# Halo attention with keys stationary, and the first two modulation pairs summed by TensorE from turned weights

## What was changed

Opening: two pairs' rows come from a new array `ada_t`, in which 128 x 128 blocks of the adaLN matrix stand with the input channel on the partitions. TensorE multiplies them with silu(c) as one column, 8 blocks a row; VectorE only adds the bias from PSUM. The orders of PE, ACT and DVE around blocks 0 to 2 change, `keep_clock(pY, 14)` goes and `keep_clock(pB, 9)` becomes 6; the squares of the norm get more buffers.

Halo: the keys are the weights and the 4 halo query columns move, so scores stand with keys on partitions, [128, 4, 7]. The maximum is taken per partition, turned, reduced, and spread by a matmul with a diagonal; the sum of exponentials is a matmul with ones. Nothing is turned at the end.

```diff
-                    sp.dma_start(ada_first[0][:, n], ada_pairs[0][:, n])...
+                    sp.dma_start(ada_first[k][:, n], a["ada_t"][2 * k + n])...      # k < MOD_PE = 2
@@ PE, opening
-        keep_clock(pB, 9)
+        def modulation(k):
+            pe.wait_ge(s("cols_ready"), 2)
+            for n in range(2):
+                pe.wait_ge(s(f"row_loaded{KD * n + k}"), 16)
+                for kd in range(KD):
+                    ins = mm(mod_sums[k][:, n:n + 1], ada_first[k][:, n, kd * P:(kd + 1) * P], c_col[:, kd:kd + 1],
+                             start=(kd == 0), stop=(kd == KD - 1))
+            ins.then_inc(s("mod_summed"), 1)
+        modulation(0)
+        keep_clock(pB, 6)
...
                 with_hi(name, k)
-            if k == 1:
-                pe.wait_ge(s("w_split"), 3)
-            if k:
+            if k == 0:
+                modulation(1)
+            if k > 1:
                 split_products(LAGGED, k - 1)
             pe.wait_ge(s("h_ready"), k + 1)
             for name in STARTUP:
                 with_lo(name, k)
-            if k == 0:
-                keep_clock(pY, 14)
+            if k == 1:
+                pe.wait_ge(s("w_split"), 3)
+                split_products(LAGGED, 0)
@@ DVE, opening
-        d(ada(M_SH1, ada_first[0][:, 0, :]))
-        d(ada(M_SC1, ada_first[0][:, 1, :]))
+        def scales_of_sums(k, sums):
+            dve.wait_ge(s("mod_summed"), k + 1)
+            TT(mod[:, k:k + 1], sums[:, 0:1], col("adab", k), ADD)
+            STT(scale1[:, k:k + 1], sums[:, 1:2], sc_b1[:, k:k + 1], col("n1", k), ADD, MUL).then_inc(s("mod_ready"), 1)
         normed(0, 0)
-        scales(0)
+        scales_of_sums(0, pX[:, HALF:HALF + 2])
         normed(0, 1)
         for i in range(2):
             low_part(i, 0, 1)
         normed(1)
         lo(0)
-        modulation(1)
-        for i in range(2):
-            low_part(i, 1, KD)
+        low_part(0, 1, KD)
+        scales_of_sums(1, pY[:, HALF:HALF + 2])
+        low_part(1, 1, KD)
+        normed(2)
+        lo(1)
         low(2)
-        for k in range(1, KD):
+        modulation(2)
+        for k in range(2, KD):
@@ PE, halo
-            for c0, c1 in ((0, HALF), (HALF, HKEYS)):
-                ins = mm(pX[0:2 * HB, c0:c1], d_qh[:], d_k[:, c0:c1], start=True, stop=True)
+            for kb in range(HKB):
+                ins = mm(pX[:, kb * HC:(kb + 1) * HC], d_k[:, kb * P:(kb + 1) * P], d_qh[:], start=True, stop=True)
+        def halo_max(h):
+            pe.wait_ge(s("d_hm_ready"), 3 * h + 1)
+            tr(pX[0:HC, HALF:HALF + P], d_m[:], ident[:])
+        def halo_spread(h):
+            pe.wait_ge(s("d_hm_ready"), 3 * h + 2)
+            mm(pX[:, P:P + HC], ones[0:HC, :], d_diag[:], start=True, stop=True)
+        def halo_total(h):
+            pe.wait_ge(s("d_hp_ready"), h + 1)
+            mm(pX[:, HALF:HALF + HC * HKB], ones[:], flat(d_e[:]), start=True, stop=True)
-        def halo_weights_T(h):
-            for kb in range(HKEYS // P):
-                ins = tr(pX[:, kb * 2 * HB:(kb + 1) * 2 * HB], d_hs[:, kb * P:(kb + 1) * P], ident[0:2 * HB, 0:2 * HB])
...
-                mid = {2: lambda: halo_scores(h - 1), 6: lambda: weights_T(h - 1)}
+                mid = {2: lambda: halo_scores(h - 1), 5: lambda: halo_max(h - 1), 6: lambda: weights_T(h - 1)}
...
-            window(("dk", h), mid=mid | {7: lambda: q_sums(h)})
+            window(("dk", h), mid=mid | {7: last_of_keys})       # halo_spread(h - 1), q_sums(h)
...
-                halo_weights_T(h - 1)
+                halo_total(h - 1)
@@ ACT
-            act_(d_hs[:], d_hs[:], ACT.Exp, scale=SLOPES[h], bias=nmx[0:2 * HB, 2:3], accum_out=rsum[0:2 * HB, 2:3])
+            act_(d_e[:], d_e[:], ACT.Exp, scale=SLOPES[h])
@@ DVE, halo
-            one(v.tensor_tensor_reduce(out=d_hs[:], in0=pX[0:2 * HB, 0:HKEYS], in1=d_Rh[:], ...))
-            TS(nmx[0:2 * HB, 2:3], mx[0:2 * HB, 2:3], -SLOPES[h], None, MUL)
+            one(TT(d_e[:], pX[:, 0:HKB * HC].rearrange("p (k c) -> p c k", c=HC), d_Rh[:], ADD))
+            v.reduce_max(d_m[:], d_e[:], mybir.AxisListType.X)
...
-            TS(d_hs[:], d_hs[:], rinv[0:2 * HB, 2:3], None, MUL)
+            one(v.reduce_max(d_mt[:], pX[0:HC, HALF:HALF + P], mybir.AxisListType.X))
+            TS(d_diag[:], ident[0:HC, 0:HC], d_mt[:], None, MUL)
+        def halo_less_max(h):
+            TT(d_e[:], d_e[:], pX[:, P:P + HC].unsqueeze(2).to_broadcast([P, HC, HKB]), SUB)
+        def halo_weights(h):
+            d(v.memset(d_wT[:, HKB, 0:HALO], 0.0))
+            one(v.reduce_sum(d_z[:], pX[:, HALF:HALF + HC * HKB]...))
+            one(v.reciprocal(d_z[:], d_z[:]))
+            one(TS(d_z[:, HALO:HC], d_z[:, HALO:HC], neg_lam[:], None, MUL))
+            one(TT(d_e[:], d_e[:], d_z[:].unsqueeze(2).to_broadcast([P, HC, HKB]), MUL))
+            TT(d_wT[:, 0:HKB, 0:HALO], d_e[:, 0:HALO, :]..., d_e[:, HALO:HC, :]..., ADD)
```

More of the change, by code:

```diff
@@ L50 @@
 DH, DD = 4, 64
-HB = 32
 HKEYS = T - OWN
+HKB = HKEYS // P
+HC = 2 * HALO
 F = 2816
@@ L88 @@
       ("qg", 1), ("kg", 1), ("conv", 3 * NT_FF), ("convb", NT_FF), ("lre", PAIRS), ("lim", PAIRS),
-      ("ldt", PAIRS), ("lam", 4), ("valid", KD), ("hvalid", HALO)]
+      ("ldt", PAIRS), ("lam", 4), ("c", KD), ("valid", KD), ("hvalid", HALO)]
 V, V_END = {}, 0
@@ L95 @@
 ADA_FIRST = 2 * KD
+MOD_PE = 2
 BRANCHES = (0, 2, 1)
@@ L116 @@
 RAW_GATES = 13
-GATE_HALO, GATE_WT, GATE_HWT, GATE_PV, GATE_OSUM = 2, 6, 7, 10, 12
+GATE_HALO, GATE_HMAX, GATE_HSPREAD, GATE_WT, GATE_HSUM, GATE_PV, GATE_OSUM = 2, 4, 5, 6, 7, 10, 12
 def schedule():
@@ L253, in build @@
     one_col = con.new("one_col", [P, 1])
-    d_qh = nc.alloc_sbuf_tensor_at("d_qh", [P, 2 * HB], F32, offset=BASE + con.at)
+    hl = Region(con.at, con.at + size([P, GLA_HEADS * GLA_DK]))
+    d_qh = hl.new("d_qh", [P, HC])
+    d_Rh = hl.new("d_Rh", [P, HC, HKB])
+    d_e = hl.new("d_e", [P, HC, HKB])
+    d_m = hl.new("d_m", [P, HC])
+    d_z = hl.new("d_z", [P, HC])
+    d_mt = hl.new("d_mt", [HC, 1])
+    d_diag = hl.new("d_diag", [HC, HC])
     gkw = con.new("gkw", [P, GLA_HEADS * GLA_DK])
@@ L259, in build @@
     neg_lam = con.new("neg_lam", [P, 1])
-    half_scale = con.new("half_scale", [2 * HB, 1])
     subg = con.new("subg", [P, 1])
@@ L276, in build @@
     s_BC = con.new("s_BC", [P, 4, PAIRS, S5H])
+    c_col = cols[:, V["c"]:V["c"] + KD]
     l_re, l_im = cols[:, V["lre"]:V["lre"] + PAIRS], cols[:, V["lim"]:V["lim"] + PAIRS]
@@ L307, in build @@
     lr_w = st.new("lr_w", [P, KD, P], F32R)
+    squares = [x_sq[:, k] for k in range(4)] + [n_full[:, 0], n_full[:, 1], x_sq[:, 0], x_sq[:, 1]]
     lr_raw = st.new("lr_raw", [P, KD, GLA_LR])
@@ L355, in build @@
     d_sq = nc.alloc_sbuf_tensor_at("d_sq", [P, T], F32, offset=BASE + df.at)
-    d_hs = nc.alloc_sbuf_tensor_at("d_hs", [2 * HB, HKEYS], F32, offset=BASE + df.at)
     df.at += 4 * T
@@ L362, in build @@
     d_R = df.new("d_R", [P, T])
-    d_Rh = df.new("d_Rh", [2 * HB, HKEYS])
     d_q = df.new("d_q", [P, NQ])
@@ L540, in _ @@
         for k in range(KD):
-            if k == 0:
+            if k < MOD_PE:
                 for n in range(2):
-                    sp.dma_start(ada_first[0][:, n], ada_pairs[0][:, n]).then_inc(s(f"row_loaded{KD * n}"), 16)
+                    sp.dma_start(ada_first[k][:, n], a["ada_t"][2 * k + n]).then_inc(s(f"row_loaded{KD * n + k}"), 16)
             else:
@@ L783, in _ @@
                 pe.wait_ge(s("sq_added"), n + 1 + hf * (n == KD // 2 - 1))
-                ins = mm(pY[:, hf * HALF:(hf + 1) * HALF], ones[:], x_sq[:, 2 * n % 4, hf * HALF:(hf + 1) * HALF],
+                ins = mm(pY[:, hf * HALF:(hf + 1) * HALF], ones[:], squares[2 * n][:, hf * HALF:(hf + 1) * HALF],
                          start=(n == 0), stop=(n == KD // 2 - 1))
@@ L787, in _ @@
                     ins.then_inc(s("ss_summed"), 1)
-            if n < 2:
+            if n == 0:
                 ins.then_inc(s("sum_used"), 1)
-        keep_clock(pB, 9)
+        mod_sums = [pX[:, HALF:HALF + 2], pY[:, HALF:HALF + 2]]
+        def modulation(k):
[8 more added lines that the diff above has]
+        keep_clock(pB, 6)
         def z(i):
@@ L988, in halo_scores @@
             pe.wait_ge(s("d_max"), 2 * h + 2)
-            for c0, c1 in ((0, HALF), (HALF, HKEYS)):
-                ins = mm(pX[0:2 * HB, c0:c1], d_qh[:], d_k[:, c0:c1], start=True, stop=True)
+            for kb in range(HKB):
+                ins = mm(pX[:, kb * HC:(kb + 1) * HC], d_k[:, kb * P:(kb + 1) * P], d_qh[:], start=True, stop=True)
             ins.then_inc(s("d_hscores"), 1)
+        def halo_max(h):
+            pe.wait_ge(s("d_hm_ready"), 3 * h + 1)
+            tr(pX[0:HC, HALF:HALF + P], d_m[:], ident[:]).then_inc(s("d_h_full"), 1)
+        def halo_spread(h):
+            pe.wait_ge(s("d_hm_ready"), 3 * h + 2)
+            mm(pX[:, P:P + HC], ones[0:HC, :], d_diag[:], start=True, stop=True).then_inc(s("d_h_full"), 1)
+        def halo_total(h):
+            pe.wait_ge(s("d_hp_ready"), h + 1)
```

(120 more changed lines are left out.)

## The computation

```python
c_act = silu(c)                                    # (1, 1024)
mod = (c_act @ ada_w + ada_b)[:, None, :]          # 1024 -> 6 * 1024
sh1, sc1, gt1, sh2, sc2, gt2 = split(mod, 6)
h = rms_norm(x, norm1_g) * (1.0 + sc1) + sh1
proj = h @ w_in                                    # all three mixers and the gates
...
def diff_attention(q, k, v, ...):                  # 4 heads, 2 halves of 64, causal, ALiBi
    s = einsum('bqhjd,bkhjd->bhjqk', q_blk, k)
    s = where(dist >= 0, s - slope * dist, -inf)
    p = softmax(s)
    w = p[:, :, 0] - lam * p[:, :, 1]
    return einsum('bhqk,bkhe->bqhe', w, v)
...
x = x + gt1 * (merged @ w_out)
h = rms_norm(x, norm2_g) * (1.0 + sc2) + sh2
x = x + gt2 * conv_gated_mlp(h, ...)               # causal convolution of width 3
```

## Baseline

| what | value |
| --- | --- |
| median of 3 runs | 567.79 us (567.57 to 568.17) |
| the profiled execution | 570.06 us, span 568.2 us |
| PE busy | 550.9 us (97%) |
| DVE busy | 380.7 us (67%) |
| ACT busy | 227.0 us (40%) |
| chain that ended last | PE 79%, DVE 9%, DMA 7%, ACT 1% |
| HBM read | 107.44 MB |

### Its profile

The page is one execution under the profiler, slowest core; times in us unless marked ns, Lnnn a source line. Parts: engine busy times, 40 slices in busy tenths (PEclk is TensorE's granted clock), DMA queues, the critical chain, the costliest instruction groups (busy, mean ns, idle before and its releaser), DMA issues.

```text
span 568.2 us, 9401 instructions; the slowest of 8 cores (561.9 to 568.2 us)
## 1 busy us (share of the span) xinstructions
PE 550.9 (97%) x3664; PEld 470.6 (83%) x3664; DVE 380.7 (67%) x930; ACT 227.0 (40%) x370; POOL 67.2 (12%) x126
## 2 busy tenths in 40 slices
PE   8779999998999999999999999999999999999996
PEld 6457888887888887687777778899999999999884
DVE  5789947997795839788784977853033176555783
ACT  4755523531251125354345442423212354333661
POOL 2000000000021100320011101210100013222200
PEclk9997999999999999999999999999999999999999
DMA  8997242733356463553451136876899999999981
GB/s 231 316 330 230 75 134 89 203 131 112 112 130 194 138 183 90 170 129 111 163 181 48 48 112 195 271 233 208 224 287 313 282 284 329 330 323 328 284 305 37
DMA packets 33150, 112.13 MB, mean 197 GB/s; under 512 B 3729, under 2 KB 6609, under 8 KB 32722
## 3 DMA queue, kind: packets, MB, share of 16 engines
q1 hardware_dynamic: 24562, 87.27, 48.8%
q0 software_dynamic: 6848, 22.71, 13.4%
q10 hardware_dynamic: 1696, 1.55, 1.1%
HBM read 107.44 MB, written 2.90 MB: 194 GB/s over the span
## 4 chain that ended last, share of the span: by engine, by line
PE 79%; DVE 9%; DMA 7%; ACT 1%; issue 1%; SPq 1%; DVEq 0%; ACTq 0%
PE pB L700 19%; PE pA L748 12%; PE pB L748 10%; PE pA L700 7%; PE pX L1147 5%; PE pY L748 4%; DMA ada_place<-in_ada 4%; DMA ada_ring<-in_ada 3%; PE pB L762 2%; PE pA L762 2%; PE pY L700 2%; PE pX L700 2%; DVE ada_ring L1635 1%; PE pX L990 1%; PE pA L834 1%
## 5 line engine op out<-in xcount | busy, mean ns | idle before, releaser
L700 PE MATMUL pB<-h_hi,w_lo 128*128 128x512 f32 x208 | 63.6, 393 | 0.0
L700 PE MATMUL pB<-h_hi,w_hi 128*128 128x512 f32 x176 | 59.4, 419 | 0.0
L700 PE MATMUL pB<-h_lo,w_hi 128*128 128x512 f32 x176 | 55.0, 394 | 0.0
L1635 DVE CUSTOM_DVE_ANT_0 ada_ring<-ada_ring,c_bc 128x1024 f32<-128x1024 f32 x34 | 40.2, 1218 | 14.7 <-DMA ada_ring<-in_ada 14.2
L700 PEld LDWEIGHTS pB<-h_hi,w_lo 128*128 128x128 f32 x208 | 39.2, 189 | 8.7
L748 PE MATMUL pA<-h_q,w_raw 128*128 128x130 f32 x320 | 39.9, 277 | 0.1
L700 PEld LDWEIGHTS pB<-h_hi,w_hi 128*128 128x128 f32 x176 | 31.1, 190 | 10.4 <-issue 5.2
L700 PEld LDWEIGHTS pB<-h_lo,w_hi 128*128 128x128 f32 x176 | 33.3, 189 | 7.4
L748 PEld LDWEIGHTS pA<-h_q,w_raw 128*128 128x128 f32 x320 | 37.5, 190 | 2.1 <-issue 1.6
L636 POOL DMA_DIRECT2D ada_ring<-in_ada x16 | 11.5, 721 | 172.3 <-DVE mod_raw L1635 133.6
L2105 DVE TENSOR_TENSOR down_lo<-down_raw,down_hi 128x1024 fp32r<-128x1024 f32 x22 | 26.5, 1236 | 2.6 <-ACT down_hi L1481 2.5
(11 more groups left out here) (470 smaller groups left out, 1172.6 us busy)
## 6 DMA issues: line engine op xcount, KB each, us to landing
w_raw<-in_w_in SPq DMA_DIRECT2D x52, 512.0 KB, 5.3
w_raw<-in_w_up SPq DMA_DIRECT2D x44, 512.0 KB, 8.6
ada_ring<-in_ada POOLq DMA_DIRECT2D x16, 1024.0 KB, 6.7
down_raw<-in_w_down SPq DMA_DIRECT2D x22, 512.0 KB, 8.5
ada_place<-in_ada SPq DMA_DIRECT2D x6, 1024.0 KB, 24.2
w_raw<-in_w_branch SPq DMA_DIRECT2D x12, 512.0 KB, 6.1
w_raw<-in_w_out SPq DMA_DIRECT2D x8, 512.0 KB, 7.8
xT<-in_x SPq DMA_DIRECT2D x3, 1024.0 KB, 10.1
```

The costliest lines, as they stand in the source:

```text
L700: ins = mm(dst[:, hf * HALF:(hf + 1) * HALF], w[:, k, :], h[:, k, hf * HALF:(hf + 1) * HALF], start=start, stop=stop)
L1635: return v.tensor_tensor_reduce(out=tile, in0=tile, in1=c_bc[:], scale=1.0, scalar=0.0, op0=MUL, op1=ADD, accum_out=mod_raw[:, n:n + 1])
```

## Expected

TensorE, busy 97% of the span, was taken to set the time. From 567.8 us, 4.5 for the opening and 3.0 for the halo left 560.3; predicted 560.5 us, range 557 to 565.

## On the chip

Change in run time: +0.34%.

The changed kernel takes 569.82 us (median of 12; 567.68 for the kernel before, measured beside it). The ratio is 1.0034, 95% interval 1.0023 to 1.0045: slower by about 1.9 us (0.0034 x 567.7) where 7 us less was forecast. In some executions the cores of a die run at a lower granted clock and some per cent longer, so ratios are taken from the others alone, of which the kernel with the new opening alone has four, the one with only the first pair on TensorE six, and the one with 128-column products only two.

A forecast was written before the change was run, and what follows sets the result against it.

The forecast's parts named there:

- the second pair mostly replaces the filler: Opening, TensorE: the second modulation pair's sums mostly take the place of 28 filler matmuls, which last 3.29 us.
- TensorE so reaches block 2 some 4 us earlier: Opening: TensorE was expected at block 2 some 4 us earlier; 4.5 us gained in all, 1 to 6.
- a pair of sums, put at 2.1 us: Opening, TensorE: 32 weight loads with one column each, bounded at 3.8 us and estimated at about 2.1.
- TensorE keeps most of the clock: Opening: most of the granted clock stays, though a new 2 us gap ahead of block 2 may drop it.
- The first pair's sums on TensorE, put at 0.5 to 2 us on the path: Opening: the first modulation pair, summed by TensorE, lies on the path and costs 0.5 to 2 us.
- 3.0 us forecast: Halo attention: 0.9 us less per head, four times, is 3.5 us; about 0.5 is given back.
- round trips: Halo: new trips through VectorE and ScalarE, each in TensorE's order, give back about 0.5 us.
- scores were put at 1.1 us per head: Halo, per head: 14 loads of keys with 4 columns take 0.9 to 1.65 us, estimated 1.1, against 1.72 before.
- three small products, put at 0.4 us: Halo, per head: three small products on TensorE take 0.4 us, where the turns took 0.65 us.
- The rival named in the forecast: Loads cost 0.19 us each: opening 4 us later, halo scores 0.9 us more per head, stalls; 570 us; slower 0.06.

## Review

### Why the prediction was wrong

**The main cause.** Two rows of the adaLN matrix times silu(c) give one modulation pair, the shift and scale of a block of 128 channels. The second pair's sums, moved to TensorE, stand in its order behind block 0's products with h_hi and take 3.6 to 4.5 us, where VectorE, idle by then, did them in 2.4 us as soon as their rows had landed. The kernel before, core 6:

```profile
31.66 1.22 DVE L1635 CUSTOM_DVE_ANT_0 ada_place<-ada_place,c_bc 128x1024 f32<-128x1024 f32 x1 [1.56 <-DMA ada_place<-in_ada]
34.15 0.21 DVE L1650 SCALAR_TENSOR_TENSOR scale<-mod_raw,sc_b,cols 128x1 f32<-128x1 f32 x1
```

Block 1's scale came at 36.7 us in place of 33.6 (median of the cores), and block 2 of the prefix products started on TensorE at 45.9 us in place of 43.7. About half of these 3.1 us is a later start of the sums (32.7 us on TensorE, 31.1 on VectorE), the rest their length. With these sums alone put back on VectorE, and the filler back in their place on TensorE, the opening went from a ratio of 1.0032 to 0.9985 to the kernel before, 2.7 us, and block 2 started 3.1 us earlier.

**The step that failed: that the second pair mostly replaces the filler, and TensorE so reaches block 2 some 4 us earlier.** It was priced as work of TensorE, and the filler's 3.29 us (28 records that only keep TensorE busy) seemed to pay for it. But nothing hung on the filler: behind block 1's first products TensorE had to wait for the residue from VectorE in any case, on all eight cores (2.85 us on core 6), so the filler's 3.29 us were not on the path. Block 1's scale, its rounded part, its residue and then pair 2 on VectorE, on the other hand, all hang on the sums. With half of the second sums left out, the scale came 2.5 us earlier and block 2 too, and the ratio fell to 1.0014. In the changed kernel block 2 came 2.1 us later than before, not 4 earlier.

**The term that was mis-sized: a pair of sums, put at 2.1 us.** At full clock 32 records took 3.63 us, 0.113 us each, and with 128 columns in place of one 3.73 us, 0.117 each; the filler's took 3.29/28 = 0.118. With 64 weight columns and 128 moving ones a record took 0.062 us. So from 1 to 128 moving columns cost nearly nothing here, and the number of weight columns sets the pace. For the 2.1 us the forecast named no row; its one figure near that, 0.062 us a record, is of records that load only 64 weight columns. The Trainium skill, "TensorE: Matmul & The Clock Gate", section "LDWEIGHTS (loading the stationary operand)", gives the time of a load as P/1.2 ns for P weight columns; worked out from that, an estimate for 128 is 107 ns. The traces come near it, at 113.

**That TensorE keeps most of the clock failed too; it is the smaller part of the loss.** In the median core the clock was at half for 6.8 us of the opening, against 3.4 before, and this made the sums and block 0's products later still. The forecast had read the clock from core 6, where it was at half for 6.8 us before the change; the median core had only 3.4 to win back, and two cores nothing. With 128 copies of the column in place of one the clock stayed at 1.00 on all cores until 44 us: scale and block 2 came 1.9 us earlier than with one column, but the last turn of the output only 0.6 us (560.6 us against 561.2). With the second pair on VectorE it came at 558.9. So of the 2.3 us by which the new opening lies behind that kernel, 1.7 were left at full clock.

**What was right in the opening: the order.** The residue of block 1 ahead of pair 2 on VectorE, with every sum left where it was, gave 0.9985 (0.9970 to 1.0000), and the last turn came 1.5 us earlier (557.9 against 559.5). The first pair's sums on TensorE, put at 0.5 to 2 us on the path, did end about 1.8 us later (scale of block 0 at 27.7 us in place of 25.8), and block 0's products started 2.7 us later (29.7 against 27.0). With the order and these sums together the ratio was 0.9985 as well, and block 2 started at 43.5 us against 42.6 with the order alone, so these sums bought nothing. In the changed kernel their lateness also pushes the second pair's sums back, which stand behind block 0's products; no run has the second pair on TensorE without the first, so how much of the loss comes this way is not shown.

**Halo: 3.0 us forecast (3.5 less 0.5 for round trips), some 0.4 us found.** The scores were put at 1.1 us per head with the keys as weights; the 14 records take 1.73 us against 1.72 for the four wide ones before. It is the same mis-sized record, with 128 weight columns. The three small products, put at 0.4 us, show 1.06 us of busy time per head, partly under their neighbours, against 0.65 for the turns that they replace. From the first attention scores of the first head to the last turn of the output the profiled core took 331.05 us (230.34 to 561.39) against 331.46 (231.06 to 562.52). From the first halo scores on, the median core took 326.5 us before, 326.2 with only the halo changed and 326.1 with both parts. The kernel with only the halo changed measured a ratio of 0.9988 (0.9978 to 0.9999). The round trips cost nothing visible: TensorE shows no wait on the new products, on any of the eight cores.

**What the sum is now.** In the medians of the cores the changed kernel starts block 2's residue products, and all behind them, 1.5 us later (49.6 against 48.1), takes back 0.4 us in the heads, and comes to the last turn 1.1 us later (560.55 against 559.45). The metric, the slowest of eight, says 1.9 us (1.3 to 2.6). The rest is not explained by single traces. The rival named in the forecast, loads of 0.19 us each and 570 us, came near the time by luck, for a wrong reason: that is how long one weight-load record lasts, not how far apart they come. Its stalls of the halo's round trips did not come either.

### What to carry to other kernels

Before work is moved to an engine because filler stands there, ask what waits for its result: nothing waits for filler, and an engine that runs in program order gives the result only behind what stands ahead. Price a matmul with few moving columns by the spacing of records with as many weight columns, from a row of the same shape; turning 4 wide records into 14 narrow ones saved nothing here. When a change carries a new order along with moved work, run the order alone: here it was the only part of the opening that gave anything back.

### What the runs showed of the hardware

TensorE's granted clock fell in stretches in which the profile lists it as busy for 4.00 of 4.00 us. In the kernel with the new opening alone, 32 one-column records stand in a row, and the clock fell to 0.50 (1.2 GHz) on all eight cores, between 24.7 and 28.4 us, under these records or just behind them; the same records with 128 columns, at nearly the same pace (3.73 us against 3.63 for 32), left it at 1.00 (2.4 GHz) on all eight until 44 us. The one-column records did not always do it: with the first pair alone on TensorE the clock fell there on seven of eight cores, in the changed kernel on five, and on two more at 20 us, ahead of them. The Trainium skill, "TensorE: Matmul & The Clock Gate", section "Part 1: The HAM clock gate (the "warmup" mystery)", lets the clock follow how busy the array has been; in these two runs the profile's rows list TensorE as busy alike, and the granted clock differed.
